# One decoder layer on eight cores: two programs by role, modulation on VectorE, gates inside the attention

## What was changed

The program is written anew. Both roles are built into one kernel, and a value read at the start picks one. The first core takes positions 0 to 1121 and makes K and V for those alone; the second takes 1122 to 2047 (with two more before them for the convolution) and makes K and V for all 2048, with all of h kept on the chip, so each weight is loaded once. Modulation is a running sum on VectorE over w_ada rows loaded uncast by the hardware queue: its first third in three pieces ahead of the projections, in tiles of 2048 columns; the rest beside the projections, in tiles of 1024 columns on the first core and 512 on the second. The gate projections move into the attention loop and stay on the chip. Attention takes up to 256 queries per step; a query block's probabilities become the weights against V with a column of ones. Barriers give way to dependencies by buffer. The diff, cut to its core:

```diff
...
-        specs = [(w_ada, FC, p * 512, 512) for p in range(2 * D // 512)]
-        upp = (len(units) + len(specs) - 1) // len(specs)
...
-        for half in range(2):
-            fill_hbuf(hbuf2, Bhb2, xT_ctx, half * c.KVH, c.KVH, half * c.KVH, c.KVT)
-            specs = [(w_in, FC, OK_ + p * 256, 256, p * 2) for p in range(NPV)]
-            run_ada(specs, cons_F(hbuf2, Bhb2, tiles_of(c.KVH, c.KVT), epi_qk("kg", kT_s), half * c.KVH))
-            flush_pending()
-            specs = [(w_in, FC, OVB + p * 256, 256, p) for p in range(NPV)]
-            run_ada(specs, cons_T(hbuf2, Bhb2, c.KVH // 128, "vB", half * c.KVH, c.KVT))
-        fill_hbuf(hbuf2, Bhb2, xT_loc, 0, NT, S, c.TT)
...
-                    lambda e: e.matmul(pb[ob][:, 0:256], lhsT=hs_v[k][:, kb, 0:128], rhs=pTr.v[pt], start=first, stop=last, skip_group_check=True),
-                    lambda e: e.matmul(pb[ob][:, 256:512], lhsT=hs_v[k][:, kb, 128:256], rhs=pTr.v[pt], start=False, stop=last, skip_group_check=True),
-                    lambda e: e.matmul(pb[lb][:, 0:256], lhsT=ones_b, rhs=pTr.v[pt], start=first, stop=last),
...
+class Role:
+    def __init__(self, c, r):
+        S = c.S
+        self.r = r
+        self.halo = 2 if r else 0
+        self.tL = c.MA - 2 if r else 0
+        self.tE = S if r else c.MA
+        self.sp = (self.tL // 128) * 128
+        self.nctx = self.tE
+        self.nl = self.tE - self.tL
+        self.nout = self.nl - self.halo
+        self.lo = self.tL - self.sp
+        self.nLh = self.nctx - self.sp
+        self.nN = self.sp
+        self.nkb = (self.nctx + 127) // 128
+        self.chunks = list(range(self.sp // 128, self.nkb))
+        self.kp = [min(128, self.nctx - 128 * b) for b in range(self.nkb)]
+
...
+            wslot[k] = arena[:, a:a + FC * 256].bitcast(BF16).rearrange("p (a b) -> p a b", a=FC)
...
+    def ada_units(ring, acc, cols, paced=False, eng="dve"):
+        units = []
+        todo = [(c0, gw, kc) for c0, gw in cols for kc in range(FC)]
+        state = {"issued": 0}
+        prev = []
+
+        def issue(upto):
+            while state["issued"] <= min(upto, len(todo) - 1):
+                c0, gw, kc = todo[state["issued"]]
+                k = ring.next()
+                P.op("sp", lambda e, k=k, c0=c0, kc=kc, gw=gw: e.dma_start(out=ring.v[k][:, 0:gw], in_=T.w_ada[kc * 128:(kc + 1) * 128, c0:c0 + gw]), writes=[ring.b[k]], dsem=ring.s[k],
+                     deps=hist[-3:-2] if paced else ())
+                state["issued"] += 1
+
...
+                    P.op(eng, lambda e: e.scalar_tensor_tensor(out=acc.v[a][:, 0:gw], in0=ring.v[k][:, 0:gw], scalar=csil[:, kc:kc + 1], in1=acc.v[a][:, 0:gw],
+                                                                 op0=ALU.mult, op1=ALU.add), reads=[ring.b[k], Bsil], writes=[acc.b[a]])
+                if kc == FC - 1:
+                    def fin():
+                        j0 = c0 // 128
+                        P.op("pe", [(lambda e, l=l: e.matmul(pb[6][:, j0 + l:j0 + l + 1], lhsT=acc.v[a][:, l * 128:(l + 1) * 128], rhs=ones_f[:, 0:1],
+                                                             start=True, stop=True)) for l in range(gw // 128)],
+                             reads=[acc.b[a], Bones], writes=[Bpb[6]], acc=True)
+                    prev.append(fin)
...
+    PCS = [(0, FC // 2), (FC // 2, FC * 3 // 4), (FC * 3 // 4, FC)]
...
+    interleave(ua[:cuts[1]], us, cuts[1] - 1)
+    mod1(0)
+    WS.prefetch()
+    interleave(ua[cuts[1]:cuts[2]], uf[0])
+    mod1(1)
+    u3 = ua[cuts[2]:]
+    n3 = len(u3) * 3 // 5
+    interleave(u3[:n3], uf[1])
+    n4 = len(u3) - n3
+    for i, u in enumerate(u3[n3:]):
+        u()
+        for ci in range(i * NH // n4, (i + 1) * NH // n4):
+            first_part(ci)
+    if r0:
+        wbufs["B"][0] = Buf("wB", ad0.b)
+        WS.enabled.add("B")
+        WS.prefetch()
+    mod1(2)
+    for u in uf[2]:
...
+    adW = min(1024 if r0 else 512, D)
+    adcols = [(g, adW) for g in range(2 * D, 6 * D, adW)]
...
+        bg += stat_units(rsN, BrsN, tilesN, 0) + fill_units(hN, [[b, b, b] for b in BhN], rsN, BrsN, tilesN, 0, range(FC))
...
+        bg.extend(ada_units(ad, acc1, adcols, True))
...
+            tl = [(hN, BhN[i:i + 1], t0, tw, t0) for i, (t0, tw) in enumerate(tilesN)] if nN else []
+            tl += [(hL, BhT[i], t0, tw, t0 + R.sp) for i, (t0, tw) in enumerate(tilesL)]
+            for hv, Bh, t0, tw, g0 in tl:
+                bk = rot("g", GB)
+                mm_group(pb[bk][:, 0:tw], [(wv[:, kc, l * 128:(l + 1) * 128], hv[:, kc, t0:t0 + tw]) for kc in range(FC)], wb + Bh, bk)
+                flush_pending()
+                epi_qk(("K", g // 2), "kg", bk, tw, T.kT_s[g * 128:(g + 1) * 128, g0:g0 + tw])
+                bg_pace(tw)
...
+        fns = [(lambda e, cm=cm: e.matmul(sv[0:kp, cm, 0:W], lhsT=hk[k][:, cm, kb * 128:kb * 128 + kp], rhs=hq[k][:, cm, qs - tL:q1 - tL],
+                                          start=(cm == 0), stop=(cm == 1 and not diag), skip_group_check=True)) for cm in range(2)]
+        if diag:
+            fns += [(lambda e, cm=cm: e.matmul(sv[0:kp, cm, d0 - qs:d1 - qs], lhsT=mskt[:, 0:kp], rhs=mskt[:, 128 + d0 - kb * 128:128 + d1 - kb * 128],
+                                               start=False, stop=(cm == 1), skip_group_check=True)) for cm in range(2)]
...
+                    bk = 2 + (b % 2) * 2 + cm
+                    wr.append(Bpb[bk])
+                    fns.append(lambda e, a=a, z=z, cm=cm, bk=bk, b=b: e.matmul(pb[bk][0:z - a, 0:257], lhsT=pT[pt][0:kp, cm, a - qs:z - qs],
+                                                                            rhs=hv_[k][0:kp, kb, 0:257], start=(kb == 0), stop=(kb == b)))
...
+        chs = gate_chunks(h)
+        steps = [(q0, q1, kb) for (q0, q1) in qtiles for kb in range((q1 + 127) // 128)]
...
+            pv = qk(h, q0, q1, kb)
+            cum += wts[i]
+            upto = min(len(chs), cum * len(chs) * (3 if h == H - 1 else 2) // (tot * 2) + (2 if r0 and h > 0 and i > 1 else 0))
+            while done < upto:
+                chs[done]()
+                done += 1
...
+            with e.If(r > 0):
+                progs[1].replay(eng, e)
+            with e.Else():
+                progs[0].replay(eng, e)
...
```

More of the change, by code:

```diff
@@ L9 @@
 BF16 = mybir.dt.bfloat16
+I32 = mybir.dt.int32
 AF = mybir.ActivationFunctionType
@@ L49, in __init__ @@
         self.NCST = n
+        self.narrow = [2.0 ** (-8.0 * (h + 1) / H) * 128 > 45.0 for h in range(H)]
 class Sem:
@@ L105, in op @@
             for r in b.readers.values():
-                dd[id(r)] = r
+                if not (r.eng == "pe" and eng == "pe" and not r.is_dma):
+                    dd[id(r)] = r
         o.deps = list(dd.values())
@@ L122, in op, with assign @@
         return o
[L124 to L143, removed]
+    def assign(self, final):
+        for o in final:
+            o.needs_sig = True
         for eng in self.ENG:
@@ L169, in replay, with __init__ @@
                     ins.then_inc(o.sem.h, 1)
[L171 to L200, removed]
+        if eng == "sp":
+            fin = {}
+            for o in self.final:
+                fin[o.sem.name] = max(fin.get(o.sem.name, (0, None))[0], o.val), o.sem
+            for v, s in fin.values():
+                e.wait_ge(s.h, v)
 class Arena:
-    def __init__(self, ap, nwords):
-        self.ap, self.n, self.top = ap, nwords, 0
+    def __init__(self, ap, start, end, after=()):
+        self.ap, self.top, self.end, self.after = ap, start, end, list(after)
+        self.bufs = []
     def alloc(self, shape, dt):
@@ L212, in alloc @@
         self.top += words
-        assert self.top <= self.n, f"arena overflow {self.top} > {self.n}"
-        v = self.ap[:, off:off + words]
+        assert self.top <= self.end, f"arena overflow {self.top} > {self.end}"
+        v = self.ap[0:shape[0], off:off + words]
         if dt != F32:
@@ L221, in alloc, with buf, fits @@
         return v
+    def buf(self, name):
+        b = Buf(name, self.after)
+        self.bufs.append(b)
+        return b
+    def fits(self, words):
+        return self.top + words <= self.end
 class Ring:
@@ L225, in __init__ @@
         self.v = [A.alloc(shape, dt) for _ in range(n)]
-        self.b = [Buf(f"{name}{i}") for i in range(n)]
-        self.s = [P.dsem(f"{name}{i}") for i in range(n)] if with_sem else None
+        self.b = [A.buf(f"{name}{i}") for i in range(n)]
+        self.s = [P.sem(f"{name}{i}") for i in range(n)] if with_sem else None
         self.n, self.i = n, 0
@@ new lines, in emit @@
+                for ti, (t0, tw) in enumerate(ut):
+                    bk = rot("u", list(range(8)))
+                    n = tw - 1 if ti == len(ut) - 1 else tw
+                    mm_group(pb[bk][:, 0:tw], [(wv[:, kc, l * 128:(l + 1) * 128], h2[:, kc, t0:t0 + tw]) for kc in range(FC)], wb + Bh2, bk)
```

(215 more changed lines are left out.)

1504 lines of the change are left out of this document (876 added, 628 removed).

## What the kernel has to compute

```python
mod = silu(c) @ w_ada + b_ada          # (B, 6D): shift1, scale1, gate1, shift2, scale2, gate2
h = rms(x, norm1_g) * (1 + scale1) + shift1
zu, zv, zq, zk, zvb, za, zb = split(h @ w_in)          # w_in: (D, 7D)
y_a = gelu(zu) * (tril(w_spatial) @ rms(gelu(zv)) + b_spatial)   # chunks of 128, 16 groups
y_b = rms(softmax1 @ v - lam * softmax2 @ v) * (1 - lambda_init) # causal, ALiBi, q and k normed
x = x + gate1 * ((sigmoid(za) * y_a + sigmoid(zb) * y_b) @ w_out)
h2 = rms(x, norm2_g) * (1 + scale2) + shift2
a = causal_conv3(h2 @ w_up) + conv_b                   # w_up: (D, 2F)
x = x + gate2 * ((silu(a_gate) * a_val) @ w_down)      # w_down: (F, D)
```

## Baseline

| | before |
|---|---|
| time, median of 3 runs | 11932.45 us (11928.96 to 12591.97) |
| profiled execution, slowest core's span | 11783.4 us (the eight cores 11710.4 to 11783.4) |
| TensorE busy | 10329.1 us, 88% |
| VectorE, ScalarE, GpSimd busy | 2647.2, 2097.3, 1108.7 us |
| mean granted TensorE clock, slowest core | 0.921 |
| moved by DMA | 1236.29 MB, mean 105 GB/s |

### Profiler output for the unedited kernel

One profiled execution on the slowest core, in us unless ns is written; L12 is line 12 of the kernel. 1 busy time (PEld: TensorE's weight loads), 2 busy tenths in 40 slices (PEclk: granted clock), 3 DMA queues, 4 the chain that ended last, 5 costly groups with the idle time before them and its releaser, 6 DMA issues.

```text
span 11783.4 us, 177468 instructions; the slowest of 8 cores (11710.4 to 11783.4 us)
## 1 busy us (share of the span) xinstructions
PE 10329.1 (88%) x72322; PEld 6600.6 (56%) x72322; DVE 2647.2 (22%) x2527; ACT 2097.3 (18%) x4255; POOL 1108.7 (9%) x902
## 2 busy tenths in 40 slices
PE   3539997997999999997888886887999999999999
PEld 1224684486886666665555553554666666654444
DVE  0025314512000000254334342013222222210000
ACT  1221002101220000113444452002111111100000
POOL 0000000000000000001111111000000000011111
PEclk7669998998999999998888887998999999999999
DMA  9989998899889999992111114657878865665555
GB/s 157 178 164 111 111 112 144 105 112 156 104 106 115 110 114 116 112 119 65 55 43 59 39 59 71 101 96 134 113 103 110 110 94 83 89 142 99 99 98 89
DMA packets 1821226, 1236.29 MB, mean 105 GB/s; under 512 B 59344, under 2 KB 1716368, under 8 KB 1820304
## 3 DMA queue, kind: packets, MB, share of 16 engines
q0 software_dynamic: 1434080, 807.45, 57.6%
q1 hardware_dynamic: 386352, 417.49, 12.5%
HBM read 1885.86 MB, written 146.31 MB: 172 GB/s over the span
## 4 chain that ended last, share of the span: by engine, by line
PE 79%; DMA 11%; another core or an unknown queue 2%; DVE 2%; issue 1%; SPq 1%; ACT 1%; POOL 1%; DVEq 0%; ACTq 0%; POOLq 0%
PE pb L338 55%; PE pb L895 10%; DMA arena<-w_in 4%; DMA arena<-xT_loc 3%; PE pb L649 3%; PE pb L664 3%; DMA arena<-xT_ctx 3%; PE pb L645 2%; PE pb L665 2%; PE pb L666 2%; PE pb L360 1%; DVE arena L615 1%; PE pb L652 1%; DMA outT<-arena 0%
## 5 line engine op out<-in xcount | busy, mean ns | idle before, releaser
L338 PE MATMUL pb<-arena 128*128 128x342 bf16 (+3 forms) x54912 | 7216.8, 290 | 812.9 <-DMA arena<-w_ada 299.0
L338 PEld LDWEIGHTS pb<-arena 128*128 128x128 bf16 x54912 | 4929.6, 98 | 3091.1 <-issue 879.5
L895 PE MATMUL pb<-arena 128*128 128x512 bf16 x5504 | 1207.6, 383 | 105.3 <-DVE arena L868 77.5
L487 DVE RECIPROCAL arena<-arena 128x512 f32<-128x512 f32 (+1 forms) x224 | 649.2, 2898 | 2530.3 <-ACT arena L484 2530.3
L895 PEld LDWEIGHTS pb<-arena 128*128 128x128 bf16 x5504 | 541.3, 99 | 771.5 <-issue 136.2
L658 ACT ACTIVATE arena<-pb,arena 128x256 bf16<-128x256 f32 x1728 | 794.8, 473 | 913.4 <-PE pb L649 735.9
L812 ACT ACTIVATE arena<-pb 128x342 f32<-128x342 f32 x516 | 235.2, 456 | 2124.0 <-PE pb L338 2124.0
L645 PE MATMUL pb<-arena 128*128 128x128 bf16 x3456 | 520.1, 236 | 44.2 <-DVE arena L628 23.7
L664 PE MATMUL pb<-arena 128*128 128x256 bf16 x1728 | 521.4, 302 | 19.7 <-ACT arena L658 19.6
L797 DVE TENSOR_SCALAR arena<-arena 128x1024 f32<-128x1024 f32 x172 | 139.7, 812 | 1710.8 <-ACT arena L812 1710.8
L665 PE MATMUL pb<-arena 128*128 128x256 bf16 x1728 | 516.5, 299 | 0.0
(11 more groups left out here) (85 smaller groups left out, 4006.1 us busy)
## 6 DMA issues: line engine op xcount, KB each, us to landing
arena<-w_in POOLq DMA_DIRECT2D x144, 2048.0 KB, 28.8
arena<-w_up POOLq DMA_DIRECT2D x86, 2048.0 KB, 18.1
arena<-w_ada POOLq DMA_DIRECT2D x64, 2048.0 KB, 27.3
arena<-w_down POOLq DMA_DIRECT2D x344, 256.0 KB, 3.8
arena<-xT_ctx SPq DMA_DIRECT2D x256, 256.0 KB, 12.4
arena<-w_ada POOLq DMA_DIRECT2D x16, 4096.0 KB, 126.4
arena<-w_out POOLq DMA_DIRECT2D x16, 2048.0 KB, 25.7
actT_s<-arena SPq DMA_DIRECT2D x86, 256.0 KB, 4.0
```

What stands on the lines that cost most here:

```text
L338: fns = [(lambda e, l=l, r=r, i=i: e.matmul(psap, lhsT=l, rhs=r, start=(i == 0), stop=(i == n - 1))) for i, (l, r) in enumerate(pairs)]
L487: P.op("dve", lambda e: e.reciprocal(out=rq2.v[r2][:, 0:tw], in_=rq.v[r][:, 0:tw]), reads=[rq.b[r]], writes=[rq2.b[r2]])
L895: fns.append(lambda e, kcl=kcl, l=l, tt=tt, first=first, last=last: e.matmul(pb[l * NTT + tt][:, 0:DH], lhsT=wv[:, kcl, l * 128:(l + 1) * ...
```

## Timing with the edit

Run time went down by 24.1%.

| | after |
|---|---|
| time, median | 9062.73 us |
| ratio to the kernel before | 0.7595, 95% interval 0.7573 to 0.7617 |
| profiled execution, slowest core's span | 9059.2 us (core 3; the eight cores 9014.8 to 9059.2) |
| TensorE busy | 8289.3 us, 92% |
| mean granted TensorE clock, core 3 | 0.989 |

The account below looks back on a forecast made before the run. TensorE, by moving columns, was taken to bound the kernel after its start. The second core's 8435 us of TensorE work plus 800 start, 200 DMA, 100 waits and 150 outside the span gave about 9,690; predicted 9,700 us, range 9,300 to 10,250.

Parts of the forecast that it names:

- columns on TensorE at the old price: After the start, TensorE time follows moving columns, at the old kernel's 0.429 us per thousand columns.
- 800 us for the start: Start: 134 MB of w_ada plus twice 18 MB of x must land; 800 us taken, between 600 and about 1000.
- 3065 us of columns: Projections on the second, longer core: 7.14 million columns on TensorE, 3065 us.
- 200 us for DMA in the projections: Projections: cast weights (1410 us) and modulation (950 us) come close to TensorE's time on the first core; 200 us added.
- 860 us for attention: Attention on the second core: about 5150 matmuls at the old 167 ns each, 860 us.
- 815 us for the gates: Gates woven into attention on the second core: 1.9 million more columns, 815 us.
- 3695 us for output, up and down: Output, up and down stages on the second core: 8.61 million columns, 3695 us.
- 100 us of waits between stages: Between the stages: waits adding 100 us to the sum.
- 150 us outside the span: Time outside the profiled span: 150 us added to the sum.
- 20.5 million columns: Old core's TensorE work: about 20.5 million columns, plus 6144 one-column modulation matmuls.
- skipping the 128x128 blocks above the diagonal: Attention: no block above the diagonal is computed, one reason given for fewer columns; no separate size.
- The way it could have ended slower: Uncast modulation on eight cores holds DMA to 105 GB/s: start 1600 us, projections 4550, total about 12,000; slower 0.02.

## Looking back

### Why the prediction was right in direction and too high in size

**The main cause.** The time fell from about 11,930 to 9,063 us because TensorE, which bounds both kernels after the start, has less to do and waits less. Counted by stages on the slowest core's span (11783 to 9059 us), half of the 2724 us comes from attention and the gates together: 1940 us for attention and 901 us for the gates (2.10 million columns at 0.429 us per thousand) became 1506 us. That half has two parts. Attention alone went from 1940 to about 1050 us: with the gate projections left out of the changed kernel, its stretch of attention went from 1514 to 1057 us, 457 less. It has half as many matmuls, 5632 against 11040, and some 100 us of the old 1940 were a wait behind the last of them. And the gates, worth 812 us by their columns, add only those 457 us, since they fill waits of attention and hold the clock at 1.00: with the same gates run in two blocks per head instead of woven, the second core's attention took 345 us more, at a clock of 0.93, and its waits for the exponentials and for the emptying of the banks that the product with V fills rose from 38 to 201 us.

**The split by role** is worth an estimated 540 us. The old cores worked on 1026 positions each besides K and V, the new second core on 928. Moving the border back by 32 positions cost the second core 176 us; 98 positions at that rate are 539 us. It overlaps with the stage account, since it shortens every stage a little.

**The start** gave 236 us, 864 to 628. **Modulation on VectorE** matters little for TensorE: the old kernel without the last two thirds of its modulation was about 73 us faster. The remaining 1,153 us lie in the other projections, output, up and down. By the two traces 1.3 million fewer columns there are an estimate of 545 us, most of it the split by role again. Waits went too: TensorE waited 123 us in the old projections for h to be filled, and 95 and 58 us for the first weights of up and output, where the new kernel waits 16 and 14 us for those. No run took these apart.

**Step by step.** The sum of the forecast was 9,690 us, 627 above the measured time. Its idea, columns on TensorE at the old price, held; its start, its sum of attention and gates and its time outside the span did not. It took:

- 800 us for the start, between 600 at the hardware queue's pace (283 GB/s) and 1000 at the old start's rate. Measured 628. The start ran at 286 GB/s, so the queue's own row was the one to use; in the old start the casting queue carried half of the bytes (73 of 147 MB) and took 68.5% of the DMA engines' time, so its rate did not carry over. 172 us too much.
- 3065 us of columns and 200 us for DMA in the projections. Measured 3176. The columns were right within 4% and the DMA, though 89% busy, cost at most some 110 us. 89 us too much.
- 860 us for attention, 5150 matmuls at the old 167 ns each, and 815 us for the gates. The sum, 1675, was 169 us too much, but both terms were wrong, and in opposite directions, so that it came this near is luck: attention alone takes about 1050, the woven gates 457. Without the gates a matmul did not become cheaper (5632 in about 1050 us, 187 ns each); there were fewer. The error was to add two stages that share an engine with idle time in one of them.
- 3695 us for output, up and down, with 100 us of waits between stages. Measured 3749, 46 us too much; the price per column held (0.424 against 0.429 us per thousand).
- 150 us outside the span. That step failed outright: the new time and span differ by 4 us. The old difference of 149 us came from two different executions, not from anything outside the span: three later runs of the old kernel took 11,806 to 11,822 us, each equal to the longest span of its cores within 2 us. Against those the ratio would be about 0.767. 146 us too much.

All five errors have the same sign and come to 622 us, and the range reached only 400 us below the forecast, so it missed. The forecast also put the old core at 20.5 million columns; its trace has 21.5 million, but the sum does not use that number.

**A cause that acted elsewhere than expected, and one not named.** The forecast named skipping the 128x128 blocks above the diagonal. All old cores ran the same 108 blocks per head (1728 steps); a new second core runs 100, so it gains little from that, and a new first core 45, which lets the border lie as late as 1122. What acted on the second core and was not named is the old position term, a matmul with weights of four rows in every step. Adding such a one, of one row and zero value, to each step and component of the new kernel made the second core's attention 290 us longer for 1664 matmuls, 174 ns each; 1728 at that price are an estimate of 300 us for the old kernel. How the rest of attention's own saving divides between the removed ones-matmul, the wider steps and the clock was not separated. That wider steps matter is shown for the second core: with at most 128 queries per step instead of 256 it took 369 us more, and TensorE's wait for the exponentials rose from 14 to 260 us. The first core took 51 us less with these steps.

**The way it could have ended slower** was DMA held at 105 GB/s by eight cores streaming uncast weights. It did not come about: the DMA moved 286 GB/s at the start and 168 GB/s through the projections.

### What to carry to other kernels

Before adding a stage's price to another's on the same engine, look at the stage's waits: independent matmuls spread between the steps of a latency-bound loop cost less than their columns, here 457 instead of 812 us, and the same matmuls in two blocks per head lose that gain (345 us). Count instructions as well as columns in attention: per pair of 128x128 blocks the old form had twelve matmuls, the new one six. And take a row's "time minus span" as an overhead only if both numbers are of one execution.

### What the runs showed of the hardware

A matmul whose weights have few rows is dear among full ones. In the old attention, TensorE's sequence (start us, us, line) and, behind it, its weight loads show it:

```profile
6001.14 0.27 PE L665 MATMUL pb<-arena 128*128 128x256 bf16 x1
6001.25 0.27 PE L666 MATMUL pb<-arena 128*128 128x256 bf16 x1
6001.36 0.27 PE L645 MATMUL pb<-arena 128*128 128x128 bf16 x2
6001.57 0.28 PE L649 MATMUL pb<-arena 4*128 4x256 bf16 x1
6001.78 0.28 PE L645 MATMUL pb<-arena 128*128 128x128 bf16 x2
```

```profile
6001.25 0.21 PEld L645 LDWEIGHTS pb<-arena 128*128 128x128 bf16 x2
6001.56 0.09 PEld L649 LDWEIGHTS pb<-arena 4*128 4x128 bf16 x1
6001.77 0.11 PEld L645 LDWEIGHTS pb<-arena 128*128 128x128 bf16 x2
```

A full 256-column matmul follows the next at 0.11 us, its weights loaded while the one before runs. The four-row one (L649) holds the sequence for 0.21 us: its load does not begin until 6001.56, 0.1 us after the load before it ended and near the end of the scores, and the next full load (6001.77) waits in turn. The Trainium skill, page "TensorE: Matmul & The Clock Gate", section "The mechanism", says in its list of what overlaps that weight loads overlap with running matmuls only when their row groups differ (the paragraph above that list also lets a load into a background weight buffer go ahead). The trace does not agree with the list: here loads of full height overlap with full matmuls (the one of 6001.25 with the matmul of 6001.25), and the load of another height comes late; the measurement decides.

In the start the DMA of this core moved 286 GB/s, 165 of 172 MB of it float32 rows by the hardware queue, with all eight cores loading at once (285 to 289 GB/s each); the old start, with half its bytes through the casting queue, moved 170 GB/s as written and about 255 GB/s as read.
